# The convolution's norm and SiLU made in the state-space stage, its terms spread evenly ahead of them, instead of in the dilated attention

## The edit

The mean, the centring, the squares, the variance, the factor and SiLU move from the attention stage into the state-space stage. TensorE meets the mean behind the products "u", where it waits for all 62 terms to be added; the variance comes behind "mt"; the products "n1" move from ahead of "u" to behind the variance. ScalarE makes four or six terms behind each row of copies up to "c2" and none later (before: two as a rule, six or eight in some places, to the end). The scaling by the factor goes from VectorE to GpSimd, with the gain moved into SiLU's own scale, and SiLU follows the last squares of the state-space stage.

```diff
@@ -935,7 +932,7 @@
                             if c >= 2:
                                 pe.wait_ge(out_done, c - 1)
                             if finish and c == 1:
-                                pe.wait_ge(own["conv_logged"], 1)
+                                pe.wait_ge(own["y_logged"], 3)
                             if before is not None:
                                 nc.tensor.matmul(out[:, :], before[0], before[1], start=True, stop=False, skip_group_check=True)
                         for j in range(i + 1):
@@ -1064,7 +1061,7 @@
 
 
     RWKV_PRODUCTS = ("lt", "l", "v", "a", "sq2", "sq2t", "ka", "up1", "sq4", "sq4t", "mv", "up2", "sq8", "g", "up3", "rk", "turn", "c1",
-                     "b", "up4", "up4t", "k", "c2", "up5", "n1", "u", "w", "q", "mt", "n2", "y1", "y2", "y3")
+                     "b", "up4", "up4t", "k", "c2", "up5", "u", "w", "q", "mt", "n1", "n2", "y1", "y2", "y3")
     RWKV_VECTOR = ("lt", "l", "started", "o32", "o64", "ka", "up1", "up2", "g", "up3", "rk", "up4", "up4t", "up5", "q", "mt")
     RWKV_SCALAR = ("v", "a", "sq2", "sq2t", "sq4", "sq4t", "mv", "sq8", "turn", "c1", "b", "k", "c2", "u", "w", "n2")
 
@@ -1102,14 +1099,20 @@
         scan_banks = [banks[(len(ring) + e) % 5] for e in range(2)]
         taps = [(j, c) for j in reversed(range(TAPS)) for c in range(CV)]
         names = ("multiplied", "kept_v", "kept_a", "stepped_0", "stepped_1", "added_0", "added_1", "ends_scaled", "term_ready", "added",
-                 "y_ready", "squared", "var_sum")
+                 "y_ready", "squared", "var_sum", "conv_mean", "conv_centred", "conv_squared", "conv_var", "conv_logged", "conv_rstd", "conv_scaled")
         with self.phases.phase(*names) as (block, multiplied, kept_v, kept_a, stepped_0, stepped_1, added_0, added_1, ends_scaled, term_ready, added,
-                                           y_ready, squared, var_sum):
+                                           y_ready, squared, var_sum, conv_mean, conv_centred, conv_squared, conv_var, conv_logged, conv_rstd, conv_scaled):
             stepped, added_to = (stepped_0, stepped_1), (added_0, added_1)
+            conv = self.conv_memory()[1]
+            conv_squares, conv_rs = self.conv_norm_memory()
+            mean_bank, var_bank = banks[5], banks[7]
 
             @block.gpsimd
             def _(pool):
                 self.conv_sums(pool, taps, term_ready, added)
+                pool.wait_ge(conv_rstd, 1)
+                for c in range(CV):
+                    nc.gpsimd.tensor_tensor(conv[:, c, :], conv[:, c, :], conv_rs, ALU.mult).then_inc(conv_scaled, 1)
 
             @block.tensor
             def _(pe):
@@ -1222,10 +1225,12 @@
                     pe.wait_ge(kept_a, in_a("c2", cc))
                     product("up5", cc, LT[cc], L2[cc])
                 for cc in range(RW):
-                    product("n1", cc, K[cc], V[cc])
-                for cc in range(RW):
                     pe.wait_ge(kept_v, in_v("up5", cc))
                     product("u", cc, IT[cc], A[cc])
+                pe.wait_ge(added, len(taps))
+                for c in range(CV):
+                    mm = nc.tensor.matmul(mean_bank[:, :], self.c("ones", P), conv[:, c, :], start=(c == 0), stop=(c == CV - 1))
+                mm.then_inc(conv_mean, 1)
                 for cc in range(RW):
                     product("w", cc, IT[cc], KA[cc])
                 for cc in range(RW):
@@ -1233,6 +1238,15 @@
                     product("q", cc, L[cc], G[cc])
                 for cc in range(RW):
                     product("mt", cc, L[cc], B[cc])
+                for c in range(CV):
+                    pe.wait_ge(conv_squared, c + 1)
+                    mm = nc.tensor.matmul(var_bank[:, :], self.c("ones", P), conv_squares[c], start=(c == 0), stop=(c == CV - 1))
+                mm.then_inc(conv_var, 1)
+                pe.wait_ge(conv_centred, CV)
+                for cc in range(RW):
+                    if cc == RW - 1:
+                        pe.wait_ge(conv_logged, 1)
+                    product("n1", cc, K[cc], V[cc])
                 for cc in range(RW):
                     pe.wait_ge(kept_a, in_a("w", cc))
                     product("n2", cc, B[cc], L2T[cc])
@@ -1268,7 +1282,7 @@
                     for cc in range(RW):
                         act.wait_ge(multiplied, made(name, cc))
                         nc.scalar.activation(to[cc], bank_of[name, cc][:, :], ACT.Copy).then_inc(kept_a, 1)
-                    more = dict(sq2t=6, mv=4, sq8=8, b=6, c2=6, w=6, n2=8).get(name, 2)
+                    more = dict(sq2t=6, sq4t=6, sq8=6, b=6, k=6, u=0, w=0, n2=0).get(name, 4)
                     self.conv_terms(act, taps, term, more, term_ready, added)
                     term += more
 
@@ -1286,12 +1300,22 @@
                 keep("k", K)
                 keep("c2", L2)
                 keep("u", L)
+                for c in range(CV):
+                    act.wait_ge(conv_centred, c + 1)
+                    nc.scalar.activation(conv_squares[c], conv[:, c, :], ACT.Square).then_inc(conv_squared, 1)
                 keep("w", L2T)
+                act.wait_ge(conv_var, 1)
+                nc.scalar.activation(conv_rs, var_bank[:, :], ACT.Ln, bias=self.c("eps5"), scale=1.0 / (CV * P)).then_inc(conv_logged, 1)
+                act.wait_ge(conv_logged, 1)
+                nc.scalar.activation(conv_rs, conv_rs, ACT.Exp, scale=-0.5).then_inc(conv_rstd, 1)
                 keep("n2", [N[:, cc, :] for cc in range(RW)])
                 assert term >= len(taps)
                 for cc in range(RW):
                     act.wait_ge(y_ready, cc + 1)
                     nc.scalar.activation(sq[:, cc, :], y[:, cc, :], ACT.Square).then_inc(squared, 1)
+                for c in range(CV):
+                    act.wait_ge(conv_scaled, c + 1)
+                    nc.scalar.activation(conv[:, c, :], conv[:, c, :], ACT.Silu, bias=self.p1("cln_b", c), scale=self.p1("cln_w", c))
 
             @block.vector
             def _(dve):
@@ -1333,6 +1357,9 @@
                     v.tensor_tensor(LT[cc], L2T[cc], bank_of["up4", cc][:, :], ALU.add).then_inc(kept_v, 1)
                 increased("up4t", IT, IT, "up3")
                 increased("up5", IT, IT, "up4t")
+                dve.wait_ge(conv_mean, 1)
+                for c in range(CV):
+                    v.scalar_tensor_tensor(conv[:, c, :], mean_bank[:, :], -1.0 / (CV * P), conv[:, c, :], ALU.mult, ALU.add).then_inc(conv_centred, 1)
                 increased("q", Fr, Fr, None)
                 dve.wait_ge(ends_scaled, RW)
                 increased("mt", MT, MT, None)
@@ -1380,57 +1407,21 @@
         for j in range(n):
             sp.dma_start(self.tile_raw[:, j, 0:kc * P], self.weight_part(name, first, j)).then_inc(landed[j], 16)
 
-    def finish_sums(self, pe, own, s):
-        nc, bank = self.nc, self.banks[7]
-        _, acc, _ = self.conv_memory()
-        if s == 1:
-            pe.wait_ge(own["y_logged"], 3)
-            for c in range(CV):
-                mm = nc.tensor.matmul(bank[:, :], self.c("ones", P), acc[:, c, :], start=(c == 0), stop=(c == CV - 1))
-            mm.then_inc(own["conv_mean"], 1)
-        if s == 3:
-            for c in range(CV):
-                pe.wait_ge(own["conv_squared"], c + 1)
-                mm = nc.tensor.matmul(bank[:, :], self.c("ones", P), self.units("h", c, 1)[:, 0, :], start=(c == 0), stop=(c == CV - 1))
-            mm.then_inc(own["conv_var"], 1)
-
     def finish_logs(self, act, own):
         _, _, rs = self.output_memory()
         for cc in range(RW):
             self.nc.scalar.activation(rs[:, cc, :], self.output_banks()[cc][:, :], ACT.Ln, bias=self.c("eps_gn"), scale=1.0 / HD).then_inc(own["y_logged"], 1)
 
-    def finish_activations(self, act, own, s, n):
-        nc = self.nc
-        _, acc, _ = self.conv_memory()
+    def finish_activations(self, act, own, s):
         _, _, rs = self.output_memory()
-        conv_log, conv_rs = self.units("h", 2, 1)[:, 0, :], self.units("h", 3, 1)[:, 0, :]
         if s == 1:
             for cc in range(RW):
                 act.wait_ge(own["y_logged"], cc + 1)
-                nc.scalar.activation(rs[:, cc, :], rs[:, cc, :], ACT.Exp, scale=-0.5).then_inc(own["y_rstd"], 1)
-        if s == 2:
-            for c in range(CV):
-                act.wait_ge(own["conv_centred"], c + 1)
-                nc.scalar.activation(self.units("h", c, 1)[:, 0, :], acc[:, c, :], ACT.Square).then_inc(own["conv_squared"], 1)
-        if s == 4:
-            act.wait_ge(own["conv_var"], 1)
-            nc.scalar.activation(conv_log, self.banks[7][:, :], ACT.Ln, bias=self.c("eps5"), scale=1.0 / (CV * P)).then_inc(own["conv_logged"], 1)
-            act.wait_ge(own["conv_logged"], 1)
-            nc.scalar.activation(conv_rs, conv_log, ACT.Exp, scale=-0.5).then_inc(own["conv_rstd"], 1)
-        if s == n + 2:
-            for c in range(CV):
-                act.wait_ge(own["conv_normed"], c + 1)
```

(25 more changed lines are left out.)

## What the kernel has to compute

```python
def _conv_mixer(u, dw_w, dw_b, ln_w, ln_b):
    z = u[..., :D_CONV] * jax.nn.sigmoid(u[..., D_CONV:])
    z = lax.conv_general_dilated(z, dw_w[:, None, :], window_strides=(1,),
                                 padding=[(CONV_WIDTH - 1, 0)],
                                 dimension_numbers=('NWC', 'WIO', 'NWC'),
                                 feature_group_count=D_CONV) + dw_b
    mu = jnp.mean(z, axis=-1, keepdims=True)
    var = jnp.mean(jnp.square(z - mu), axis=-1, keepdims=True)
    z = (z - mu) * lax.rsqrt(var + CONV_LN_EPS) * ln_w + ln_b
    return jax.nn.silu(z)
```

## Baseline

| what | before |
|---|---|
| time, median of 3 | 3472.24 us (3469.62 to 3472.49) |
| the profiled execution | 3476.4 us, span 3474.6 us |
| TensorE (PE) busy | 3320.5 us, 96% |
| VectorE (DVE) busy | 1747.5 us, 50% |
| ScalarE (ACT) busy | 1272.5 us, 37% |
| GpSimd (POOL) busy | 335.7 us, 10% |

### One profiled run, no edit

How to read it: one execution, slowest core, us unless ns; L and a number is a source line. 1 busy time by engine, 2 the same in 40 slices (tenths; PEclk the granted TensorE clock), 3 DMA queues, 4 the chain that set the end, 5 groups by cost and what they waited for, 6 DMA issues and landing times. The chain is left out here.

```text
span 3474.6 us, 52375 instructions
## 1 busy us (share of the span) xinstructions
PE 3320.5 (96%) x21106; PEld 2727.4 (78%) x21106; DVE 1747.5 (50%) x2634; ACT 1272.5 (37%) x1871; POOL 335.7 (10%) x277
## 2 busy tenths in 40 slices
PE   6999999799999999999889999988999998899998
PEld 5888879588888888878768888876888875578886
DVE  4443365554434444355464443556665355666652
ACT  3222356642223222345652222434332232642221
POOL 0000325400000000042500000010000002400000
PEclk9999999999999999999999999999999999999999
DMA  3333320023332333220023332312333240023332
GB/s 111 96 99 104 108 75 4 23 92 96 96 104 90 97 97 108 93 95 27 15 67 97 97 102 92 128 55 80 96 97 105 101 176 7 14 85 97 97 102 80
DMA packets 73607, 295.75 MB, mean 85 GB/s; under 512 B 8160, under 2 KB 9056, under 8 KB 72288
## 3 DMA queue, kind: packets, MB, share of 16 engines
q1 hardware_dynamic: 73440, 293.32, 25.8%
HBM read 291.19 MB, written 2.10 MB: 84 GB/s over the span
## 5 line engine op out<-in xcount | busy, mean ns | idle before, releaser
L441 PE MATMUL bank<-src_hi,tile_hi 128*128 128x512 f32 x2736 | 1079.1, 394 | 26.9 <-DVE tile_lo L522 26.1
L443 PE MATMUL bank<-src_hi,tile_lo 128*128 128x512 f32 x2736 | 1065.9, 390 | 0.0
L442 PE MATMUL bank<-src_lo,tile_hi 128*128 128x512 f32 x2736 | 1065.6, 389 | 0.0
L522 DVE TENSOR_TENSOR tile_lo<-raw_tiles,tile_hi 128x1024 fp32r<-128x1024 f32 (+1 forms) x486 | 625.9, 1312 | 82.1 <-ACT tile_hi L471 65.8
L441 PEld LDWEIGHTS bank<-src_hi,tile_hi 128*128 128x128 f32 x2736 | 514.1, 188 | 146.9 <-DVE tile_lo L522 26.5
L442 PEld LDWEIGHTS bank<-src_lo,tile_hi 128*128 128x128 f32 x2736 | 514.3, 188 | 112.2 <-issue 6.7
L443 PEld LDWEIGHTS bank<-src_hi,tile_lo 128*128 128x128 f32 x2736 | 514.1, 188 | 107.4
L471 ACT ACTIVATE tile_hi<-raw_tiles 128x1024 fp32r<-128x1024 f32 (+1 forms) x486 | 526.0, 1111 | 74.8 <-DMA raw_tiles<-in_b_in 33.2
L441 PE MATMUL bank<-hid_hi,tile_hi 128*128 128x512 f32 x1312 | 515.3, 393 | 25.4 <-DVE tile_lo L522 25.4
L442 PE MATMUL bank<-hid_lo,tile_hi 128*128 128x512 f32 x1312 | 514.3, 392 | 0.0
L443 PE MATMUL bank<-hid_hi,tile_lo 128*128 128x512 f32 x1312 | 513.7, 392 | 0.0
(11 more groups left out here) (338 smaller groups left out, 3154.0 us busy)
## 6 DMA issues: line engine op xcount, KB each, us to landing
raw_tiles<-in_gu SPq DMA_DIRECT2D x264, 512.0 KB, 3.4
raw_tiles<-in_down SPq DMA_DIRECT2D x96, 704.0 KB, 4.1
raw_tiles<-in_w_in SPq DMA_DIRECT2D x46, 512.0 KB, 3.4
raw_tiles<-in_a_in SPq DMA_DIRECT2D x17, 512.0 KB, 3.5
raw_tiles<-in_w_out SPq DMA_DIRECT2D x16, 512.0 KB, 3.5
raw_tiles<-in_w_mem SPq DMA_DIRECT2D x16, 512.0 KB, 3.4
masks<-in_masks SPq DMA_DIRECT2D x4, 1948.0 KB, 8.2
raw_tiles<-in_b_in SPq DMA_DIRECT2D x9, 512.0 KB, 3.6
```

Of the source, the lines that this page charges most:

```text
L441: nc.tensor.matmul(bank, wh, hi[:, kk, 0:p.n], start=(kk == 0), stop=False)
L442: nc.tensor.matmul(bank, wh, lo[:, kk, 0:p.n], start=False, stop=False)
L443: mm = nc.tensor.matmul(bank, wl, hi[:, kk, 0:p.n], start=False, stop=last and (p.kind == "gated" or s == p.h - 1))
L522: v.tensor_tensor(self.tile_lo[:, t, 0:kc * P], self.tile_raw[:, t, 0:kc * P], self.tile_hi[:, t, 0:kc * P].bitcast(F32), ALU.subtract).th ...
```

## Forecast, written ahead of the run

The mean's wait for GpSimd's 60 adds was taken to bound the state-space stage: it grows 15 to 21 us, the attention returns 8 to 11, net about +9 per layer, +18 for two: 3490 us, range 3476 to 3502.

## Timing with the edit

New time over old: 1.0076, so slower.

The changed kernel took 3500.85 us (median of 4, 3497.65 to 3502.21) against 3470.95 us (median of 4, 3469.62 to 3472.49) for the kernel before beside it: 29.9 us or 0.86% more by these medians. The ratio on record is 1.0076, with a 95% interval of 1.0064 to 1.0089: slower, clear of the noise. The predicted 3490 us were on the right side and too low; the range, up to 3502 us, held the time.

A forecast was written before the change was run, and what follows sets the result against it.

The forecast's parts named there:

- The change makes something wait: State-space stage: GpSimd's 60 adds, which nothing waited for before, now hold up the mean; first n2 14 us later.
- the mean waits for GpSimd's adds: State-space stage, behind u: TensorE reaches the mean at about 613 us, but the adds end at 619.5 us at best.
- the prediction's bound: GpSimd in the state-space stage: 60 adds take 70 us from the first terms, ending at 619.5 us at best.
- 4 us for copies held up by terms: State-space stage: ScalarE, with four term buffers and more early terms, waits for GpSimd ahead of copies TensorE needs; 4 us.
- The norm's own price: State-space stage: if the adds are never waited for, it pays only 5.5 us and the time is 3461 us.
- nine products from the mean to the first n2: TensorE behind the mean: nine products, three of them the moved n1, at 0.95 us each, plus four large matmuls, some 4 us.
- 635.7 us: State-space stage, first layer: forecast start of the first kept n2, instead of 622 us, 14 us later.
- the arrival at 613 us: State-space stage, first layer: TensorE reaches the mean after u, at about 613 us.
- The attention's return: Attention: conv-square wait, conv matmuls, two table loads and SiLU give back 8 to 11 us, not all on the path.
- +9 us per layer: Both layers: net of the stage's growth and what the attention gets back, +18 us for two.
- the predicted 15 to 21 us: State-space stage, per layer: growth from the later n2 (14 us), held copies (4 us) and SiLU (1.5 us).

## Review

### Why the prediction was right in direction, and which term it mis-sized

**The main cause.** The new spread of the convolution's terms made the kernel slower, not the moved norm. With the spread alone, and the norm left in the attention, the kernel took 1.0076 times as long as before (1.0059 to 1.0092), the same ratio as the whole change; with the norm moved and half of the terms left out, it took 0.9992 (0.9982 to 1.0002). ScalarE makes its terms and copies in the order in which they are written: a term put ahead of a copy can delay the copy, and a product of TensorE waits for the copy that frees its bank. Ahead of the first copy of "sq8" stand 32 terms instead of 20, and that copy came 9.8 us later, counted from the first copied product (37.76 against 28.00 us). TensorE's waits for copies up to the first kept n2 came to 10.4 us; before, all its waits in this stretch were 2.1 us.

**"The change makes something wait" was right; "the mean waits for GpSimd's adds" was the wrong place.** The prediction let TensorE arrive at the mean at 613 us and wait 6.5 us, until the adds end at 619.5 at best. In the changed kernel the mean began at 623.31 us, as the last add ended (623.26), with TensorE busy up to there: no wait. The bound by the adds was there, but TensorE had been stopped earlier, at ScalarE's copies, and the adds ended late because GpSimd itself stood idle for terms (4.5 us in one place). With eight term buffers instead of four the copies were less late, the adds ended 74.5 us after the first copy, as in the prediction's bound (74.6), and the wait at the mean appeared: 1.4 us.

**The mis-sized term: 4 us for copies held up by terms.** The spread alone lengthened the state-space stage by 13.6 us in the first layer and 12.8 in the second. The estimate counted only ScalarE's waits for GpSimd, which are 4.9 us in the changed kernel (2.1 before), and left out two things. The terms themselves stand ahead of copies: with GpSimd's adds cut to 64 columns the stage was still 9.2 and 8.5 us longer than before. And TensorE's granted clock fell after the waits: of the 13.6 us with the spread alone, 9.8 are idle time of TensorE and 3.8 are the same matmuls at a mean clock of 0.97 instead of 1.00. With the terms cut to 64 columns instead, which left ScalarE 22.5 of the 41.6 us that it spends on them, 12.9 and 12.1 us remained, with ScalarE waiting 21.0 us for GpSimd. The two causes do not add up, since they hold the same copies; how much of the 13 us is due to each is open.

**The norm's own price was about right.** Four matmuls, and SiLU at the end of the stage, were put at 5.5 us as the least that the stage would pay. With half the terms left out, so that TensorE hardly waits for copies, the stage grew by 6.4 and 5.1 us; in the first layer the first kept n2 came 5.0 us later and the attention 6.4.

**Two slips in the working.** The prediction counted nine products from the mean to the first n2; the diff has twelve, and its 635.7 us holds twelve and n2's own (619.5 us, thirteen times 0.95 and 4). And the arrival at 613 us still has the three products n1 ahead of the mean, from where the change takes them; with half the terms left out u came 1.9 us earlier. Without them TensorE would arrive some 2.8 us earlier, three times 0.95, and wait that much longer. This changes nothing in the forecast, which takes the mean's start from the adds and not from the arrival.

**The attention's return was at the low end.** It was put at 8 to 11 us and came to 8.1 and 7.4 us: TensorE no longer waits 4.5 us for the conv squares there, its variance matmuls, which took 3.8 us there, take 2.0 us in the stage, and ScalarE has no table loads for the norm there. How much each of these gives back was not measured.

**The sum.** Predicted was +9 us per layer, 18 in all. The two layers show +20.3 - 8.1 = 12.2 and +18.5 - 7.4 = 11.1 us, 23.3 in all, and the span grew by 25.8 us. The stage's growth, 20.3 and 18.5 us, lies in the predicted 15 to 21 us, but that is partly luck: the term for held copies was too small (4 us against some 13), and a wait at the mean that did not occur (6.5 us, or some 9 from the earlier arrival) stood in for the difference.

### What to carry to other kernels

Before side work is moved forward on an engine that also empties the products of another, place each piece by the copies behind it: in the kernel before, with the terms in the gaps between the copies, halving them gained nothing (ratio 1.0000), and the even spread cost 0.76%. The waits for the slow helper (4.9 us here) do not bound the loss; look also at whether the engine between is busy without a gap while TensorE idles. When work is moved together with a change of schedule, time each alone: here the schedule by itself cost as much as the whole change, and the move came out even where half of the terms were left out. That does not make the move free: the mean needs all 62 terms, so it wants an earlier spread, and no run shows one with all taps that holds up no copy. With eight buffers, the best of them, the kernel was still slower (3490.06 us, ratio 1.0049).

### What the runs showed of the hardware that was not expected

TensorE's granted clock fell inside the stage, behind its waits. In the kernel before it is 1.00 in every stretch from 544 to 640 us. In the changed kernel, busy time by stretch (columns as above):

```profile
574.00:576.00 2.00, 0.00 (x0) 0.00 (x0) 0.19 (x1) 1.19 (x3) 2.00 (x3) 0.97 0.00 0
576.00:578.00 2.00, 1.01 (x19) 1.05 (x21) 0.00 (x0) 2.00 (x5) 2.00 (x3) 0.50 0.00 0
578.00:580.00 2.00, 2.00 (x43) 2.00 (x41) 0.69 (x1) 1.72 (x3) 2.00 (x3) 0.50 0.00 0
580.00:582.00 2.00, 2.00 (x43) 2.00 (x42) 0.69 (x1) 0.71 (x1) 2.00 (x3) 0.50 0.03 8
582.00:584.00 2.00, 2.00 (x64) 2.00 (x62) 0.00 (x0) 1.06 (x2) 2.00 (x3) 0.83 0.00 0
584.00:586.00 2.00, 2.00 (x76) 2.00 (x72) 0.60 (x1) 1.66 (x4) 0.75 (x2) 1.00 0.00 0
```

TensorE stood idle for 3.5 us up to 576.99 us, and toward the end of that the clock fell; then it ran at 0.50, the lower of its two levels (1.2 GHz), and did 43 small matmuls in 2 us, against 76 at 1.00 (2.4 GHz). From 576 to 584 us it did 169, which at 38 per us are 4.45 us of work and took 7.01 us of busy time: 2.6 us lost behind a wait of 3.5 us. A second fall, to 0.50 at 618 to 620 us, followed an idle stretch of 3.2 us. The Trainium skill, "TensorE: Matmul & The Clock Gate", Part 1, says that the array's clock is gated to half when the array has been idle; this trace agrees, with 0.50 and 1.00.

The kernel before had such a fall too, in its attention. Behind the wait of 4.5 us for the conv squares the clock stood at 0.50 from 650 to 654 us, and there the variance matmuls took 1101 ns each; in the stage of the changed kernel, at 1.00, they took 619 ns. A price read from a row holds for the clock at which the row was taken.

A change of ScalarE's tables cost 1.3 us. The Ln of the variance ended at 636.49 us, the load ran from 636.50 for 1.28 us, and the Exp began at 637.80. The Trainium skill, "ScalarE: Activation LUTs", section "What ACT_TABLE_LOAD costs", gives about 2.66 us for a switch, load and drain together; the load agrees (1.28 us), no drain shows here, and the measurement decides.
